# Gathering 80 instead of 128 rows per expert in a mixture-of-experts step, with the unused rows zeroed once

## What was changed

The gathers of experts 1 to 15 move rows 0 to 79 only, with the same indices. The constant indices for the other rows, and the buffer in which they were made, are gone. `xs` has 96 rows instead of 128, and GpSimd zeroes rows 64 to 95 of both its buffers once, behind its part of the context tile's norm, before the context rows of expert 0 are gathered. The loop of experts is otherwise the same.

```diff
-        xs = at("xs", B_XS, [P, 2, D])
-        fill_rows = at("fill_rows", B_YL + 7680, [P, E])
+        xs = at("xs", B_XS, [96, 2, D])
...
             pool.wait_ge(wo_half, NT)
-            link(g.iota(fill_rows[:, :], pattern=[[0, E]], base=0, channel_multiplier=1, allow_small_or_imprecise_dtypes=True))
-            link(g.tensor_copy(gather_idx[:, :], fill_rows[:, :]))
             g.memset(selr[:, 3:5, :], 0.0).then_inc(pad_ready, 1)
...
             g.tensor_tensor(rms[:, 3, c], rms[:, 1, c], half_col[:, :], ALU.pow).then_inc(rootc_ready, 1)
+            pool.wait_ge(pads_zero, 1)
             pool.wait_ge(rootc_ready, 1)
+            g.memset(xs[CAP_L:96, :, :], 0.0).then_inc(pads_zero, 1)
 
             def gather_first():
 
                 pool.wait_ge(idx_ready, 2)
+                pool.wait_ge(pads_zero, 2)
                 pool.wait_ge(hn_out[0], 48)
...
-                g.indirect_dma_start(xs[:, e % 2, :], None, hn[:, :],
-                                     bass.IndirectOffsetOnAxis(ap=gather_idx[:, e:e + 1], axis=0)
+                g.indirect_dma_start(xs[0:SLOTS, e % 2, :], None, hn[:, :],
+                                     bass.IndirectOffsetOnAxis(ap=gather_idx[0:SLOTS, e:e + 1], axis=0)
                                      ).then_inc(xs_full[e % 2], 16)
```

## The computation

```python
def _ec_moe(h, w_router, w_gate, w_up, w_down):
    Bn, T, _ = h.shape
    cap = EC_CAPACITY_FACTOR * T // N_EXPERTS
    probs = jax.nn.softmax((h @ w_router).astype(jnp.float32), axis=-1)
    gates, idx = lax.top_k(jnp.swapaxes(probs, 1, 2), cap)
    bidx = jnp.arange(Bn)[:, None, None]
    xs = h[bidx, idx]
    a = jax.nn.silu(jnp.einsum('becd,edf->becf', xs, w_gate)) * jnp.einsum('becd,edf->becf', xs, w_up)
    y = jnp.einsum('becf,efd->becd', a, w_down) * gates[..., None].astype(h.dtype)
    return jnp.zeros_like(h).at[bidx, idx].add(y)
```

## The kernel as it stood

| | us |
|---|---|
| median of 3 runs | 859.68 |
| lowest and highest | 856.98, 860.1 |
| profiled execution, its time and span | 856.98, 855.2 |
| PE busy | 832.1 (97%) |
| DVE busy | 492.8 (58%) |
| ACT busy | 236.9 (28%) |
| POOL busy | 63.0 (7%) |
| DMA over the whole span | 275.34 MB, 322 GB/s |

### One profiled run, no edit

The page is one execution under the profiler, slowest core; times in us unless marked ns, Lnnn a source line. Parts: engine busy times, 40 slices in busy tenths (PEclk is TensorE's granted clock), DMA queues, the critical chain, the costliest instruction groups (busy, mean ns, idle before and its releaser), DMA issues.

```text
span 855.2 us, 14541 instructions
## 1 busy us (share of the span) xinstructions
PE 832.1 (97%) x6053; PEld 457.8 (54%) x6053; DVE 492.8 (58%) x1197; ACT 236.9 (28%) x466; POOL 63.0 (7%) x73
## 2 busy tenths in 40 slices
PE   6999999999999999999999999999999999999995
PEld 5798899899898876333333333333333333333322
DVE  3576543859366565476646546556456456465436
ACT  6657543553253325020110110110111011011005
POOL 1000000000000002110010011011011011010033
PEclk9999999999999999999999999999999999999998
DMA  9965615442318938999999999999999999999983
GB/s 329 301 207 191 238 60 196 138 170 100 111 68 343 353 136 317 368 410 428 412 409 429 411 412 427 411 411 428 413 411 423 416 412 419 419 409 415 425 344 155
DMA packets 51046, 275.34 MB, mean 322 GB/s; under 512 B 5227, under 2 KB 14543, under 8 KB 38821
## 3 DMA queue, kind: packets, MB, share of 16 engines
q1 hardware_dynamic: 45340, 255.15, 74.2%
q0 software_dynamic: 3968, 13.83, 5.5%
q10 hardware_dynamic: 1672, 5.43, 1.6%
HBM read 260.90 MB, written 13.57 MB: 321 GB/s over the span
## 4 chain that ended last, share of the span: by engine, by line
PE 89%; DMA 3%; DVE 3%; ACT 1%; SPq 1%; issue 1%; POOL 0%; POOLq 0%; DVEq 0%
PE pair L2359 24%; PE pair L1974 17%; PE pair L2385 13%; PE pair L2336 13%; PE pair L2394 7%; PE pair L2212 5%; PE pair L1914 2%; PE pair L2009 2%; DMA scale_b<-in_w_mod 1%; DMA hn<-xr 1%; PE pair L2132 1%; PE pair L2144 1%; PE pair L2122 1%; DMA xs<-hn,first_ctx 1%; PE pair L2140 1%
## 5 line engine op out<-in xcount | busy, mean ns | idle before, releaser
L2359 PE MATMUL pair<-ring,xT 128*64 128x512 f32 x1024 | 224.1, 594 | 0.3 <-ACT xT L1123 0.3
L2359 PEld LDWEIGHTS pair<-ring,xT 128*64 128x64 f32 x1024 | 71.8, 137 | 142.4 <-issue 141.8
L2336 PE MATMUL pair<-ring,xT 128*32 128x512 f32 x1024 | 113.4, 594 | 0.9 <-DVE xT L1748 0.9
L2385 PE MATMUL pair<-ring,aT 128*64 128x512 f32 x512 | 113.4, 595 | 0.6 <-DVE aT L1753 0.6
L1131 ACT ACTIVATE xT<-xT,mod,scale 128x64 f32<-128x64 f32 x120 | 41.4, 427 | 217.0 <-DVE xT L1753 217.0
L1753 DVE STREAM_TRANSPOSE xT<-xs 32x256 f32<-32x256 f32 x180 | 78.3, 435 | 3.0
L1753 DVE STREAM_TRANSPOSE aT<-act_l 32x128 f32<-32x128 f32 x256 | 77.5, 303 | 4.1
L2385 PEld LDWEIGHTS pair<-ring,aT 128*64 128x64 f32 x512 | 35.8, 137 | 77.6 <-issue 77.6
L1974 PE MATMUL pair<-hT_hi,w_hi 128*128 128x320 f32 x320 | 76.0, 319 | 0.0
L2336 PEld LDWEIGHTS pair<-ring,xT 128*32 128x32 f32 x1024 | 31.9, 110 | 80.0 <-issue 80.0
L1974 PE MATMUL pair<-hT_lo,w_hi 128*128 128x320 f32 x320 | 73.1, 310 | 0.0
(11 more groups left out here) (305 smaller groups left out, 939.0 us busy)
## 6 DMA issues: line engine op xcount, KB each, us to landing
ring<-in_w_up SPq DMA_DIRECT2D x32, 2048.0 KB, 30.0
ring<-in_w_down SPq DMA_DIRECT2D x32, 2048.0 KB, 18.9
ring<-in_w_gate SPq DMA_DIRECT2D x31, 2048.0 KB, 25.6
p1w<-in_w_mod SPq DMA_DIRECT2D x8, 2048.0 KB, 8.0
p1w<-in_w_in SPq DMA_DIRECT2D x5, 2048.0 KB, 7.9
p1w<-in_w_mod SPq DMA_DIRECT2D x7, 1024.0 KB, 11.3
x_sb<-in_x_sample SPq DMA_DIRECT2D x8, 512.0 KB, 5.9
p1w<-in_w_out SPq DMA_DIRECT2D x2, 2048.0 KB, 8.6
```

Source lines behind the costliest of these rows:

```text
L2336: ins = mm(ctx_ps[32 * g:32 * g + 32, :], xt[:, 4 * half + j, CAP_L:96], w[:, j, n * 512:(n + 1) * 512], start=half == 0 and j == 0, stop= ...
L2359: ins = mm(ps[64 * n:64 * n + 64, :], xt[:, kk, 0:CAP_L], w[:, j, n * 512:(n + 1) * 512], start=kk == 0, stop=kk == KC - 1)
L2385: ins = mm(y_ps[0][r:r + 64, :], aT[:, j, 64 * fh:64 * fh + 64], wd[:, j, n * 512:(n + 1) * 512], start=fh == 0 and j == 0, stop=fh == 1 a ...
```

## A guess before measuring

The prediction took the expert stage to be bound by TensorE. Its terms were 0 except a few tenths at the context rows, summing to 0 to -1 us: 859.3 us, range 856.9 to 861.0 us.

## Measured

Run time went up by 1.2%.

The kernel became slower. Its median was 869.7 us (868.14 to 871.61, four runs) against 859.59 us of the kernel before; the ratio is 1.0125, with a 95% interval from 1.0105 to 1.0145. That is about 10 us more, although 2.95 MB less were moved (272.39 MB against 275.34 MB).

The account below looks back on a forecast made before the run.

Parts of the forecast that it names:

- The change takes 2.95 MB out of the DMA traffic, and this is worth 0: Expert stage, 15 gathers: 48 rows of 4 KB fewer each, 7.1 us of DMA time at 418 GB/s, claimed worth 0.
- TensorE and the DMA engines are both full, but TensorE never waits for the weights: Expert stage, two 32 us stretches: PE busy 32.00 us, DMA share about 1.0; ring loads released by TensorE's own progress.
- The memset, estimated at 2.1 us, costs 0: GpSimd, before the context gather: 2,048 elements per partition, 2.1 us, falling into its 15.73 us wait for hn; cost 0.
- The shorter gather may give back a few tenths of the 1.08 us: Before the first expert's context products: expert 1's shorter gather, issued 1.3 us behind, may give back a few tenths.
- The strongest way to the other side: Before hn's write: memset slows VectorE, write queues behind weights, context rows come later; up to 3 us; slower by over 0.5% 0.05.

## Afterwards

### Why the prediction was wrong

The forecast was 859.3 us, about as long as before; the kernel took 869.7 us.

**The main cause.** A gather of 80 partitions slows the weights' DMA traffic that runs beside it; a gather that names 128 partitions does not. Put back to 128 rows alone, with all else of the change kept, the kernel took 858.48 us, as long as before (ratio 1.000). With 128 indices of which 48 were out of bounds and dropped, so that the same 80 rows moved, it took 858.23 us. With 96 and 120 rows it took 872.61 and 887.34 us. In the stretch of a gather the core moved 340 GB/s instead of 428 (medians of 13 gathers), and a weights' packet of 16 KB took 837 instead of 611 ns.

What the runs show is that the number of partitions that one instruction names decides, not its bytes, its rows or its destination: 128 rows' worth of bytes to the same partitions, in two gathers of 64, cost 36.5 us. Why that is so is argued and not shown, since the traces don't name the DMA engine of a packet.

The Trainium skill, on its page "DMA: Bandwidth & Descriptors", section "Why a DMA increments its semaphore by 16 and not by 1", says that a transfer uses the largest number of engines up to 16 that divides the slowest dimension of both sides. An estimate from that rule is 5 rows for each of 16 engines with 80 rows, and 8 for each of 15 with 120. The section "The descriptor swizzle" of the same page of the Trainium skill says that in a transfer of 128 partitions each engine writes the partitions of one SBUF port only. If the rows of a narrower gather are dealt out in order, the two together would mean that a 128-row gather and the weights' loads keep each engine to its own port, and that the other splits have two engines at one port. The runs agree with it in every case: 128 named partitions leave the packets at 611 ns, and 64, 80, 96 and 120 raise them to between 834 and 881 ns. By the same rule of the Trainium skill the 120 rows also speak against another reading, that a DMA engine with fewer than eight rows is the trouble.

A gather of 80 rows to somewhere other than SBUF, which would test the port itself, was not run and stays open. One hint lies in the traces: the adds into `sums` also carry 80 rows, but only read SBUF, and beside them the weights' packets took 625 ns, before the change and after it.

**Step by step.**

- *The change takes 2.95 MB out of the DMA traffic, and this is worth 0, since TensorE has no idle time to give back.* Right as to the gain: with the 2.95 MB left out and 128 partitions still named, the kernel took 858.23 us against 858.48 us with them. Wrong as to the sign: it was taken for granted that fewer bytes are at worst neutral, and no term for the other packets' time was in the sum. This is the step that failed. Over 360 to 780 us, the weights' packets took 16.9 us per DMA engine beyond 613 ns each, against 2.1 us before; the packets of the GpSimd queue saved only 4.4 us (34.3 instead of 38.7 us per engine). Net, each DMA engine has about 10 us more to do.
- *TensorE and the DMA engines are both full, but TensorE never waits for the weights.* True of the profile, and misread as slack. A DMA share of 1.0 beside a PE that is never idle means that a lead is kept or being used up, and the landing times tell which. In the DMA issues of the kernel before, by window (KB, then median us from issue to landing), they grow all through the stage; first from 360 to 400 us, then from 760 to 800 us:

```profile
ring<-in_w_up SPq DMA_DIRECT2D x3, 2048.0 KB, 23.6
ring<-in_w_down SPq DMA_DIRECT2D x2, 2048.0 KB, 11.1
...
ring<-in_w_down SPq DMA_DIRECT2D x4, 2048.0 KB, 26.5
ring<-in_w_gate SPq DMA_DIRECT2D x2, 2048.0 KB, 32.3
ring<-in_w_up SPq DMA_DIRECT2D x2, 2048.0 KB, 36.2
```

  The loads were already falling behind, and the ring's lead paid for it. In the kernel after, the loads of `in_w_up` took 36.2 us already from 560 to 600 us. The chain of the kernel after then runs into them (start, us, what):

```profile
653.00 3.63 PE pair L2394 x64
656.63 0.02 issue
656.65 41.68 DMA ring<-in_w_up
698.33 0.14 issue
698.47 8.78 PE pair L2359 x32
```

  About 41.7 us is thus the landing time at which TensorE stands still. Before, the stage ended with 36.2 us, about 5.5 us short of that. So about 5.5 of the 10 us were free, and the rest came back as waits, 6.0 us in all.
- *The memset, estimated at 2.1 us, costs 0.* Right: it took 1.80 us in an idle time of GpSimd, and the kernel that kept it, with the gather put back to 128 rows, took 858.48 us, as long as before.
- *The shorter gather may give back a few tenths of the 1.08 us for which TensorE waited for the first expert's context rows.* Not so: the wait was 1.53 us in the profile after. With 128 rows and the memset it was 1.3 us and with 96 rows 1.1 us, so no trend with the rows is shown.
- *The strongest way to the other side is that the memset slows VectorE's work before the write of `hn`, for 862.5 us.* Wrong: it named the wrong path. From the first of that VectorE work to the write it took 2.96 us in both kernels (331.46 to 334.42 us before, 332.72 to 335.68 us after). The context gather was issued 12.6 us after the write of `hn` (335.68 to 348.26 us), against 12.7 us before (334.42 to 347.16 us).

**Where the microseconds lie.** The two profiled spans differ by 13.0 us (855.2 and 868.2 us). The experts started 1.3 us later (first product at 337.19 instead of 335.87 us), which the first phase had already brought, before anything that the change touches: GpSimd's wait ahead of the first changed instruction ended at 319.80 instead of 318.51 us. Then came 0.45 us for the context rows, 6.0 us of waits for `in_w_up`, and about 3.3 us because TensorE ran at its lower clock behind the two longer waits: a group of 32 products took 8.78 and 8.56 us instead of 7.02 us. Up to the end of the last gate and up products that makes about 11 of the 11.8 us by which they ended later (841.74 against 829.93 us); the last 1.2 us lie in the tail behind it.

### What to carry to other kernels

Where an indirect gather into SBUF runs beside a saturated stream of full-width loads, try letting it name all 128 partitions, and drop the rows that aren't wanted with out-of-bounds indices: in this kernel that kept 424 GB/s where a gather cut to 80 partitions left 340 (medians over 13 gathers). Count a smaller transfer as a gain only when the packets of its neighbours are as short as before. And read an always-full DMA beside a never-idle TensorE by the landing times along the stage: if they grow, the kernel lives on its lead, and the first added microseconds can be free (about 5.5 here) while the next ones are not.

### What the runs showed of the hardware

- A gather of 64, 80, 96 or 120 partitions lengthened 16 KB packets of other transfers from 611 ns to between 834 and 881 ns while it ran, at an unchanged DMA share of about 1.0. Here the share of busy time didn't show the loss; GB/s at an equal share did.
- Indices that fail the bounds check cost a gather a small packet each (720 more packets under 512 B for 720 dropped rows), and no payload. The gather's issue took GpSimd 1,017 ns instead of 966 ns (medians).
- After a wait of 2.34 us TensorE ran for a short while at the lower of its two clocks, 1.2 GHz. The granted clock was 0.50 from 700 to 701 us of the kernel after, and 1.00 again from 702 us; behind the first wait, of 0.81 us, it stayed at 1.00. By window:

```profile
698.00:702.00 4.00, 3.54 (x10) 1.32 (x12) 0.00 (x0) 0.00 (x0) 0.00 (x0) 0.57 1.05 382
700.00:701.00 1.00, 1.00 (x5) 0.31 (x3) 0.00 (x0) 0.00 (x0) 0.00 (x0) 0.50 1.13 422
702.00:703.00 1.00, 1.00 (x8) 0.42 (x6) 0.00 (x0) 0.00 (x0) 0.00 (x0) 1.00 1.03 332
```

  So a starved matmul stream paid for the wait a second time, with about 1.8 us (8.78 instead of 7.02 us for the next 32 products).
